# Four waits of the mixer narrowed or moved: query norm order, one-bank wait, attention product, output transposes

**Profiler page.** How to read it: one execution, slowest core, us unless ns; L and a number is a source line. 1 busy time by engine, 2 the same in 40 slices (tenths; PEclk the granted TensorE clock), 3 DMA queues, 4 the chain that set the end, 5 groups by cost and what they waited for, 6 DMA issues and landing times.

```text
span 1084.1 us, 12137 instructions
## 1 busy us (share of the span) xinstructions
PE 1016.4 (94%) x4861; PEld 417.8 (39%) x4861; DVE 283.7 (26%) x629; ACT 108.3 (10%) x219; POOL 31.9 (3%) x31
## 2 busy tenths in 40 slices
PE   8999989999999999999998899999999899989987
PEld 5755444333333333333333243333333333323322
DVE  2342443222222222222222122221222222122212
ACT  2031120000000000000000000000000000000000
POOL 0430100000000000000000000000000000000000
PEclk9999999999999999999999999999999999999999
DMA  9942597999999999999999999999999999999994
GB/s 315 362 193 101 218 378 300 425 427 427 428 428 427 427 427 426 428 427 427 429 426 429 427 426 429 427 426 430 427 427 426 429 429 426 428 428 427 429 425 173
DMA packets 38021, 425.90 MB, mean 393 GB/s; under 512 B 3888, under 2 KB 4912, under 8 KB 13296
## 3 DMA queue, kind: packets, MB, share of 16 engines
q1 hardware_dynamic: 36736, 424.07, 93.5%
q10 hardware_dynamic: 1232, 1.05, 0.3%
HBM read 424.06 MB, written 1.05 MB: 392 GB/s over the span
## 4 chain that ended last, share of the span: by engine, by line
PE 55%; DMA 41%; DVE 1%; issue 1%; ACT 0%; POOL 0%; ACTq 0%; SPq 0%; DVEq 0%; POOLq 0%
DMA ring<-in_w_down 32%; PE bank L1435 23%; PE bank L1454 11%; DMA ring<-in_w_gate_up 8%; PE bank L1080 4%; PE bank L1403 4%; PE bank L1416 3%; PE bank L1301 3%; PE bank L1118 2%; PE bank L1382 1%; DMA ring<-in_w_in 1%; PE bank L1447 1%; PE bank L1410 1%; PE bank L1136 0%; PE bank L1421 0%
## 5 line engine op out<-in xcount | busy, mean ns | idle before, releaser
L1435 PE MATMUL bank<-ring,xT 128*64 128x512 f32 x2048 | 454.8, 595 | 1.6 <-DMA ring<-in_w_gate_up 1.4
L1454 PE MATMUL bank<-ring,xT 128*64 128x512 f32 x992 | 223.2, 596 | 40.5 <-DMA ring<-in_w_down 40.5
L1435 PEld LDWEIGHTS bank<-ring,xT 128*64 128x64 f32 x2048 | 142.1, 137 | 271.9 <-issue 250.7
L996 DVE TENSOR_TENSOR h<-h,bank 128x512 f32<-128x512 f32 x128 | 81.9, 682 | 256.4 <-PE bank L1416 256.4
L1454 PEld LDWEIGHTS bank<-ring,xT 128*64 128x64 f32 x992 | 68.9, 137 | 190.8 <-issue 128.0
L950 DVE TENSOR_TENSOR xT<-bank,table 128x512 f32<-128x512 f32 x30 | 20.7, 691 | 219.2 <-PE bank L1403 219.2
L1416 PE MATMUL bank<-area 64*128 64x512 f32 x256 | 72.9, 647 | 0.9 <-ACT area L658 0.9
L982 DVE TENSOR_SCALAR area<-bank 128x512 f32<-128x512 f32 x32 | 22.1, 692 | 195.8 <-PE bank L1435 195.8
L1403 PEld LDWEIGHTS bank<-area,xr 128*128 128x128 f32 x480 | 60.9, 202 | 30.0 <-issue 30.0
L1403 PE MATMUL bank<-area,xr 128*128 128x128 f32 x480 | 66.7, 294 | 5.6 <-issue 5.6
L1080 PE MATMUL bank<-ring,xT 128*128 128x512 f32 (+1 forms) x128 | 54.3, 564 | 2.7 <-DMA ring<-in_w_in 1.6
(11 more groups left out here) (184 smaller groups left out, 401.7 us busy)
## 6 DMA issues: line engine op xcount, KB each, us to landing
ring<-in_w_gate_up SPq DMA_DIRECT2D x128, 2048.0 KB, 37.1
ring<-in_w_down SPq DMA_DIRECT2D x63, 2048.0 KB, 39.9
ring<-in_w_in SPq DMA_DIRECT2D x10, 1024.0 KB, 15.4
ring<-in_w_out SPq DMA_DIRECT2D x4, 1024.0 KB, 15.2
ring<-in_w_down SPq DMA_DIRECT2D x4, 512.0 KB, 23.8
ring<-in_mixer_table SPq DMA_DIRECT2D x1, 1136.0 KB, 17.2
xT<-in_xT SPq DMA_DIRECT2D x4, 272.0 KB, 4.2
ring<-in_w_in ACTq DMA_DIRECT2D x4, 256.0 KB, 7.6
```

Of the source, the lines that this page charges most:

```text
L996: V.tensor_tensor(o, o, bank[b + j][:], ALU.add).then_inc(add_sb, 1)
L1435: ins = T.matmul(bank[f][CAP * j:CAP * (j + 1), :], lhs, src[:, c0:c0 + 512], start=False, stop=(k == KT - 1))
L1454: ins = T.matmul(o[CAP * j:CAP * (j + 1), :], left[:, i, CAP * c:CAP * (c + 1)], src[:, i * D + j * 512:i * D + (j + 1) * 512], start=(c = ...
```

**Timings so far.**

| what | value |
|---|---|
| time, median of 3 | 1084.66 us (1084.65 to 1085.85) |
| the profiled execution | 1085.92 us, its span 1084.1 us |
| PE busy | 1016.4 us (94%) |
| DVE, ACT, POOL busy | 283.7, 108.3, 31.9 us |
| HBM read over the span | 424.06 MB, mean with writes 392 GB/s |
| chain that ended last | PE 55%, DMA 41%, DVE 1%, issue 1% |
| DMA rate, slices 2 to 4 (54 to 135 us) | 193, 101, 218 GB/s |
| DMA rate, slices 7 to 38 | 425 to 430 GB/s |

**Computes.**

```python
proj = _rms_norm(h, norm_mix_g) @ w_in          # q_a k_a v_a | q_r k_r v_r | g_r
q = _rms_norm(q, q_gain)                        # per head of 64
k = _rms_norm(k, k_gain)
scores = q @ k.T * 64 ** -0.5 - slopes * dist   # chunk-causal window, plus a sink column
probs = softmax([scores, sink])[..., :-1]
attn = _rms_norm(probs @ v, attn_out_g)         # per head
ret  = _group_norm_heads(((q_r @ k_r.T) * decay) @ v_r, ret_norm_g) * silu(g_r)
h = h + concat([attn, ret]) @ w_out
# then, per expert e of 32, top 4 of 32 per token:
y = ((up + 1.0) * gate * sigmoid(1.702 * gate)) @ w_down[e] + b_down[e]
```

**Patch.** VectorE norms the queries before it copies the turned keys out of PSUM. The values' projection waits for 12 score tiles read instead of 16. In the gate projection the attention product of tile 0 stands at k step 2 instead of 1, its transpose at 3 instead of 2, and the transposes of the second tile's probabilities at 1 instead of 3. The four sets of transposes of the mixed result move from between the phases of the output projection to inside them, the first to the end of the gate projection, with another PSUM bank.

```diff
--- before.py
+++ after.py
@@ -348,7 +348,7 @@
         LOGIT_BANKS, RANK_BANKS, TOTAL_BANK = (0, 7), (1, 3), 2
         KR_BANKS, QR_BANKS = (0, 1, 7, 4), (2, 3, 0, 4)
         ATT_BANKS = (2, 3, 0, 2)
-        MIXT_BANKS, OUT_BANKS, HT_BANKS = (4, 7, 3, 2), (5, 6, 7, 4), (3, 2, 5, 6)
+        MIXT_BANKS, OUT_BANKS, HT_BANKS = (5, 7, 3, 2), (5, 6, 7, 4), (3, 2, 5, 6)
 
         def slot(s):
             return ring[:, s * SLOT:(s + 1) * SLOT]
@@ -743,6 +743,15 @@
             V.tensor_scalar(knm.rearrange("p (a b) -> p a b", a=2), kam.unsqueeze(1).broadcast_to([64, 2, HD]),
                             ssk[0:64, 4:5], None, ALU.mult).then_inc(kn_ready, 1)
 
+            dve.wait_ge(proj_sb, 2)
+            sq = sqk[:, 0:1024]
+            link(V.tensor_tensor(sq.rearrange("p (a b) -> p a b", a=NT), nat_q, nat_q, ALU.mult))
+            link(V.tensor_reduce(ssq[:], sq.rearrange("p (a b) -> p a b", a=16), X, ALU.add))
+            variance(ssq[:], HD)
+            rstd_wait()
+            nq = nat_q.rearrange("p t (a b) -> p (t a) b", b=HD)
+            V.tensor_tensor(nq, nq, spread_cols(ssq, 16, HD), ALU.mult).then_inc(qn_ready, 1)
+
             for i in range(2):
                 r = slice(64 * i, 64 * i + 64)
                 dve.wait_ge(qkT_ps, 1)
@@ -751,15 +760,6 @@
                 dve.wait_ge(qkT_ps, 2)
                 V.tensor_scalar(kz[r, i:2 * KV_HEADS:2, 0:META], bank[6][r, 0:64].rearrange("p (a b) -> p a b", a=2)[:, :, 0:META],
                                 tab("g_k")[r], None, ALU.mult).then_inc(qkT_sb, 1)
-
-            dve.wait_ge(proj_sb, 2)
-            sq = sqk[:, 0:1024]
-            link(V.tensor_tensor(sq.rearrange("p (a b) -> p a b", a=NT), nat_q, nat_q, ALU.mult))
-            link(V.tensor_reduce(ssq[:], sq.rearrange("p (a b) -> p a b", a=16), X, ALU.add))
-            variance(ssq[:], HD)
-            rstd_wait()
-            nq = nat_q.rearrange("p t (a b) -> p (t a) b", b=HD)
-            V.tensor_tensor(nq, nq, spread_cols(ssq, 16, HD), ALU.mult).then_inc(qn_ready, 1)
 
             for t in range(NT):
                 dve.wait_ge(qkT_ps, 3 + t)
@@ -1064,7 +1064,7 @@
                 src = slot(0) if g == KV else next_chunk()
                 if k0 == 0 and g == VR:
                     pe.wait_ge(proj_sb, KR + 1)
-                    pe.wait_ge(score_sb, 2 * HEADS)
+                    pe.wait_ge(score_sb, 2 * 6)
                 if k0 == 0 and g == GR:
                     pe.wait_ge(proj_sb, QR + 1)
                 for kk in range(per):
@@ -1264,15 +1264,15 @@
                 if k == 0:
                     pe.wait_ge(att_sb, RH + 1)
                 elif k == 1:
+                    transpose_probs(1, 0, 0)
+                    transpose_probs(1, 0, 1)
+                elif k == 2:
                     pe.wait_ge(proj_sb, VR + 1)
                     values(0)
-                elif k == 2:
                     retain_left(0)
                     retain(0, 0)
+                elif k == 3:
                     transpose_out(0)
-                elif k == 3:
-                    transpose_probs(1, 0, 0)
-                    transpose_probs(1, 0, 1)
                     retain(0, 1)
                     retain(0, 2)
                     retain(0, 3)
@@ -1287,6 +1287,12 @@
                     retain(1, 3)
                 elif k == 7:
                     values(1)
+                    transpose_mix(0, 0)
+
+            def transpose_mix(t, q):
+
+                pe.wait_ge(mix_ready, 2 * q + t + 1)
+                transposes(bank[MIXT_BANKS[2 * q + t]], [xr[:, t, js[4 * q + j]] for j in range(4)]).then_inc(mixT_ps, 1)
 
             project(VR, beside_values)
             project(VR, beside_values)
@@ -1323,11 +1329,6 @@
                 pe.wait_ge(lt_sb, t + 1)
                 T.matmul(bank[LOGIT_BANKS[t]][:, 2 * P:2 * P + E], lt[:, t, :], expert, start=True, stop=True).then_inc(logit_ps, 1)
 
-            def transpose_mix(t, q):
-
-                pe.wait_ge(mix_ready, 2 * q + t + 1)
-                transposes(bank[MIXT_BANKS[2 * q + t]], [xr[:, t, js[4 * q + j]] for j in range(4)]).then_inc(mixT_ps, 1)
-
             for _ in range(4):
                 w_out.append(chunk[0])
                 chunk[0] += 1
@@ -1337,22 +1338,19 @@
                 pe.wait_ge(slot_full[s], 16 * (w_out[k // 2] // EARLY + (s > 0)))
                 return slot(s)
 
-            transpose_mix(0, 0)
             for t in range(NT):
-                if t:
-                    transpose_mix(1, 0)
-                else:
-                    pe.wait_ge(pT_sb, 2 * NT)
                 pe.wait_ge(mixT_sb, t + 1)
                 for k in range(4):
+                    if k == 3:
+                        transpose_mix(1 - t, t)
                     for j in range(2):
                         ins = project_out(t, k, j)
                     if t and k % 2:
                         ins.then_inc(chunk_used, 1)
-            transpose_mix(0, 1)
-            transpose_mix(1, 1)
             pe.wait_ge(mixT_sb, 3)
             for k in range(4, 8):
+                if k == 5:
+                    transpose_mix(1, 1)
                 for j in range(2):
                     ins = project_out(0, k, j)
             ins.then_inc(out_ps, 1)
```

**Predicted.** TensorE's own queue was taken to set the time from 28 to 136 us, the DMA stream the end. Nearly all of 5.2 us of waits plus a small part of the clock's 1.7 us gave 1079.2 us, between 1077.0 and 1081.6.

**After the run.** New time over old: 0.994, so faster.

The kernel after takes 1078.52 us (median of 5, 1077.70 to 1080.56) against 1085.61 us before (median of 5, 1084.65 to 1086.27) in the same comparison. The ratio is 0.994, with a 95% interval from 0.9926 to 0.9955: of 1085.6 us that is 6.5 us faster, 4.9 to 8.0. (The two medians lie 7.1 us apart; the text goes by the ratio, which is taken over all executions.)

What follows compares the result with a forecast made beforehand.

Steps and rivals of the forecast that it cites:

- All waits of TensorE in the mixer go: TensorE from 28 to 136 us: the change addresses all five listed waits, 5.2 us in all, and adds nothing to TensorE.
- The wait ahead of the values' projection goes: TensorE before the values' projection: the 1.1 us wait goes, since bank 7 was read one score earlier.
- The query norm fits into VectorE's idle time: VectorE idles 8 us before the keys' copies, enough for the whole norm; copies still done some 5 us before TensorE needs them.
- The second tile's normed result would just be ready: Output transposes: the normed second tile's 4.9 us chain stands against 5.2 us of matmuls, so it should just be ready.
- The sum of 5.2 us: TensorE's waits from 28 to 136 us, added by their idle times: 1.3, 1.1, 0.9, and 1.1 and 0.8 us.
- A small gain from the clock: Clock 0.72 at 94 to 100 us, about 1.7 us lost: may vanish, stay or move; a small part taken as gain.
- All of it reaches the end: First expert slot's release moves ahead with TensorE, and the whole weight stream behind it; nearly all of 5.2 us is kept.

**Why the prediction was right, and which term was mis-sized.**

**The main cause.** The kernel became 6.5 us faster (ratio 0.994, 0.9926 to 0.9955) because TensorE no longer stands still at six moments of the mixer. One execution of each kernel, both with the mixer at full clock (for the kernel before, the profile of a second run of it), shows it by the starts of the same work: from the retention keys' projection (KR) to the router's first transposes the kernel before takes 144.49 - 29.72 = 114.77 us and the kernel after 137.92 - 29.56 = 108.36 us, 6.41 us less. By stage:

| stage | before, us | after, us | gained, us | idle of TensorE in before, us |
|---|---|---|---|---|
| KR to the queries' transposes | 16.92 | 15.50 | 1.42 | 1.25 |
| to the values' projection | 22.19 | 20.92 | 1.27 | 1.06 |
| to the gate projection | 21.06 | 20.98 | 0.08 | 0 |
| to the output projection | 27.51 | 25.53 | 1.98 | 0.88 + 0.83 |
| to the router's transposes | 27.09 | 25.43 | 1.66 | 0.78 + 0.35 |
| sum | 114.77 | 108.36 | 6.41 | 5.15 |

**All waits of TensorE in the mixer go: right.** The prediction said that the change addresses each of the waits of TensorE that the trace of before lists in the mixer, 5.2 us in all, and that nothing new stands in their place. The kernel after has no wait of TensorE left between 28 and 140 us. With the query norm alone put back, its wait of 1.25 us returned, the stage took 1.42 us more, and the kernel took 1080.49 us (ratio 0.9959). With one wait for the values' eviction put back into the kernel after, the stage took 1.09 us more (1080.32 us, ratio 0.9949). With the new order of the small products alone in the old kernel, the gate projection took 0.94 us less and the kernel 1084.45 us (ratio 0.9991, 0.9981 to 1.0001, so that the time alone does not tell it from nothing). The wait ahead of the values' projection and the three around the output transposes were not put back one by one; for them the stages of the table are the evidence. In the two kernels with one wait put back, too, the starts are the evidence: their ratios have intervals that overlap that of the kernel after.

The first of those three waits has no releaser in the trace, only "issue". It was VectorE's copy of the first turned set as well: in the first execution of before the copy ended at 119.25 us and TensorE went on at 119.36 us.

```profile
118.56 0.69 DVE L830 TENSOR_TENSOR xT<-bank,table 128x512 f32<-128x512 f32 x1 [5.66 <-PE bank L1126]
```

**The wait ahead of the values' projection goes: right, with a miscount.** The prediction's reason was that bank 7, which the projection needs, had been read one score earlier than the old wait asked; it is two. Bank 7 holds the sixth of eight score products, the old wait asked for the eighth. In the kernel before VectorE had read the sixth by 64.02 us and the eighth by 68.94 us, and TensorE went on at 69.09 us.

**The query norm fits into VectorE's idle time: right.** The keys' copies end at 39.84 us, against 39.81 us before, and the transposes that need them start at 45.06 us.

**The second tile's normed result would just be ready: right, by 0.06 us.** VectorE finishes it at 117.60 us and TensorE's transposes of it start at 117.66 us, without a wait. There is no margin here: a chain on VectorE and GpSimd that took a little longer would bring a wait back.

```profile
116.91 0.69 DVE L800 TENSOR_TENSOR xr<-xr,small 128x512 f32<-128x512 f32 x1 [1.81 <-POOL small L508]
```

```profile
117.66 0.66 PE L1126 MATMUL bank<-table,xr 128*128 128x128 f32 x4
```

**The sum of 5.2 us: the term that was mis-sized.** The prediction priced each wait at the idle time of its row. The stages gained 6.41 us for 5.15 us of idle, 1.26 us or about 0.2 us more for each of the six standstills. The trace shows where that lies. In a stream the next matmuls start before the end that the profile gives the ones ahead: the KR products of before start at 29.98 us and last 7.50 us, to 37.48, yet the transposes behind them start at 37.31, 0.17 us earlier.

```profile
29.98 7.50 PE L1118 MATMUL bank<-xT,ring 128*128 128x272 f32 x32
37.31 0.60 PE L1126 MATMUL bank<-table,ring 128*128 128x128 f32 x4
```

A standstill loses this overlap, and the row counts idle time only from the end. The first products behind a standstill are also slower, 7.13 us for 16 of the output projection against 7.03 us in the stream:

```profile
125.73 7.13 PE L1301 MATMUL bank<-ring,xT 128*128 128x512 f32 x16 [0.78 <-DVE xT L830]
```

```profile
118.15 7.03 PE L1307 MATMUL bank<-ring,xT 128*128 128x512 f32 x16
```

With one wait of 0.88 us put back, the stage grew by 1.09 us, which shows the surplus on one wait alone. The Trainium skill, page "TensorE: Matmul & The Clock Gate", section "Single matmul latency", gives the latency of a single bf16 matmul a fixed part of about 166 ns at full clock, beside the part that grows with its columns. The 0.17 us of overlap in this trace is of the same size, though the matmuls here are float32 and their ends are modelled by the profiler.

**A small gain from the clock: wrong in kind.** The prediction saw a half clock at 94 to 100 us (0.72) right behind the 0.9 us standstill, said that it may vanish, stay or move, and booked a small part of its 1.7 us as gain. The kernel before, run again unchanged, had clock 1.00 in that stretch with all its waits in place. With one wait for the values' eviction put back into the kernel after, the clock was 1.00 too, and filling the old kernel's wait with products made it no faster (ratio 1.0007, 0.9996 to 1.0019). The half clock came and went between executions of one kernel. The prediction's gain came to 5.5 us and the measured one to 6.5 us. That they lie no further apart is in part luck: the 0.3 us booked for the clock stood where the 1.26 us beyond the idle time should have stood.

In the first profiles of the two kernels the mixer shows 8.10 us instead of 6.41 us, because before had that half clock and after had not. The router, from its first transposes to the first expert slot freed, then gave back 0.8 us (22.11 us against 21.32 us), since after had two half clock stretches there and before one; 0.4 us came from an earlier start of the first stages and 0.3 us was lost behind the first expert slot, which leaves the 7.4 us by which the spans differ. Read alone, that pair would put 1.7 us too much on the change. Between the second execution of before and after the spans differ by 6.7 us, close to the 6.41 us of the mixer.

**All of it reaches the end: right.** The prediction said that nearly all of the gain would be kept, since the stream of expert weights follows the moment at which TensorE frees its first expert slot, because the DMA engines stand before a full ring just before. From that moment to the end of the span it is 916.3 and 916.5 us in two executions of before, 916.7 us in after, 916.4 us with the query norm put back and 916.7 us with one wait for the values' eviction put back. With the ring slots that hold the last of the mixer's operands refilled 9.4 us later in the kernel after, it took 1079.16 us (ratio 0.9941), and the rate of the DMA engines at 150 to 160 us rose from 112 to 433 GB/s: the ring was filled in time that had been idle.

What is still open is what decides in which stretch of a single execution the half clock falls. By the granted clock from 136 to 165 us, the router had about 3.5 us of it in two profiles, 7 us in one and 10 us in five, in kernels whose router is the same.

**What to carry to other kernels.**

Price a standstill of the engine that sets the time by the difference of starts across it, not by the idle time of its row: here six waits of 5.15 us in all were worth 6.41 us. When a program streams its weights through a ring, find the last moment at which the transfers wait for the engine. In this kernel a gain of TensorE ahead of it reached the end, and the earlier release of slots, which only fills the ring sooner, was worth at most 0.7 us of the 6.5. An order of work that leaves 0.06 us between a result and its use removes a wait, but has no margin. Before a half clock stretch is put down to a wait or an order of work, look at a second execution of the same kernel.

**What the runs showed of the hardware.**

The granted clock of one stretch of one unchanged kernel was 0.72 in one execution and 1.00 in another, with waits that agree to a tenth of a microsecond; the gate projection, in which it lies, took 29.21 and 27.51 us. In the profile with the lower clock it fell to 0.50, from about 95.4 to 98.8 us, 2.4 us after TensorE had resumed from a standstill of 0.88 us; the other execution had the same standstill and no such fall. The windows of the kernel before, by single microseconds:

```profile
94.00:95.00 1.00, 1.00 (x6) 0.20 (x4) 0.00 (x0) 0.00 (x0) 0.00 (x0) 1.00 0.95 410
95.00:96.00 1.00, 1.00 (x4) 0.61 (x3) 0.00 (x0) 0.59 (x1) 0.00 (x0) 0.71 0.96 410
96.00:97.00 1.00, 1.00 (x2) 0.35 (x2) 0.00 (x0) 0.00 (x0) 0.00 (x0) 0.50 0.18 66
...
98.00:99.00 1.00, 1.00 (x3) 0.36 (x2) 0.00 (x0) 0.00 (x0) 0.00 (x0) 0.58 0.00 0
```

GpSimd's work on the biases now runs from 36.86 us, beside the keys' copies of VectorE, instead of behind them. Those copies took 0.74, 0.23, 0.76 and 0.26 us there and 0.74, 0.23, 0.76 and 0.25 us before, so running beside GpSimd cost them nothing that can be read. Another instruction of VectorE gained by GpSimd's earlier start: an elementwise subtraction of only 128x8 took 2.01 us in the kernel before, 1.99 us in its second execution and 2.00 us with the query norm put back, each time beside a GpSimd operation of 2.1 us and to the end of it, and 0.17 us in the kernel after, where GpSimd had finished by then. From the kernel before:

```profile
59.90 2.12 POOL L526 TENSOR_TENSOR ring<-ring 32x1024 f32<-32x1024 f32 x1
```

```profile
60.03 2.01 DVE L781 TENSOR_TENSOR small<-table,small 128x8 f32<-128x8 f32 x1
```

TensorE did not wait for it in any of these traces, so it is no part of the gain.
